# Early products of the recurrent branch from split halves, with part of the first gate columns inside the modulation

### Which function is being tuned?

```python
m_lat = jnp.split((s_lat @ w_mod[l] + b_mod[l])[:, None, :], N_MOD, axis=-1)
m_ctx = jnp.split(s_ctx @ w_mod[l] + b_mod[l], N_MOD, axis=-1)
hx = modulate(rmsnorm(x, norm_mix[l]), m_lat[0], m_lat[1])
hc = modulate(rmsnorm(ctx, norm_mix[l]), m_ctx[0], m_ctx[1])
qx, kx, vx, lx, lgx, bgx, cgx, ux, gx = split_cols(hx @ w_in[l])
qc, kc, vc, lc, lgc, bgc, cgc, uc, gc = split_cols(hc @ w_in[l])
...
lru_x, lru_c = lru_branch(lx, lgx, lc, lgc, lru_conv_w[l], lru_conv_b[l], ...)   # conv, two gates, scans, gelu(lgx)
...   # attention, short convolution, merge, residual
x = x + m_lat[5] * peer_ffn(hx, ...)    # 16 experts of 16384 for each of 8 heads, gathered rows
```

### Which lines change?

The early product is made from halves instead of float32: ScalarE and VectorE split the pieces in `E` into `wh` and `wl` (`early_high`, `early_low`). Two more pieces, the first turn's gate columns, are loaded into two more buffers `E` within the modulation rather than into the ring. Half of these gate columns' contraction tiles (0 to 7) are multiplied within and just behind the modulation (`early_gate`); the first recurrent turn then multiplies only parts 2 and 3. The early steps stand at other places, and some PSUM banks are exchanged.

```diff
-        E = [sb(f"e{i}", R_BR + i * HB, [P, HK, CW]) for i in (0, 1)]
+        E = [sb(f"e{i}", R_BR + i * HB, [P, HK, CW]) for i in range(4)]
...
-        EARLY_AT = {(3, 0): (0,), (3, 1): (1,), (3, 2): (2,), (3, 3): (3,), (4, 0): (4,), (4, 1): (5,), (4, 3): (6,),
-                    (5, 0): (7,), (5, 3): (8,), (6, 0): (9,), (6, 3): (10,), (7, 0): (11,), (7, 3): (12,)}
+        EARLY_AT = {(3, 2): (0,), (3, 3): (1,), (4, 0): (2,), (4, 2): (3,), (4, 3): (4,), (5, 0): (5,), (5, 2): (6,), (5, 3): (7,),
+                    (6, 0): (8,), (6, 2): (9,), (7, 0): (10,), (7, 2): (11,)}
+        GATE_AT = {(6, 3): (0, 1), (7, 1): (2, 3)}
+        MOD_BANKS = ((0, 1), (3, 5))
+        X_BANKS = (2, 6, 7)
...
             for i in range(1, LRU0 // RING + 1):
                 for n, s in enumerate(MOD_SLOTS):
                     sp.wait_ge(piece_used, 8 * (i - 1) + 2 * (n + 1))
-                    if i == MODS and s < 2:
+                    if i == MODS:
                         sp.sem_inc(arrived[s], 16)
                         continue
...
-                if i in (2, 3):
+                if i in range(2, 6):
                     sp.wait_ge(*P0.at(0, f"xT{KT - 1}"))
                     sp.dma_start(E[i - 2][:, :, :], a_stream[LRU0 + i - 2].rearrange("p (k n) -> p k n", n=CW)).then_inc(e_in[i - 2], 16)
...
             def early(k):
 
-                pe.wait_ge(e_in[k // HK], 16)
-                pe.wait_ge(*VV.at(k, "x"))
-                pe.wait_ge(*AH.at(k, "vc"))
+                p, kk = divmod(k, PIECE)
+                if kk == 0:
+                    pe.wait_ge(lo_done, p + 1)
+                pe.wait_ge(*VH.at(k, "lo_x"))
                 for blk in (0, 1):
-                    last = mm(ps[:, EARLY_BANK + blk, :], E[k // HK][:, k % HK, blk * P:(blk + 1) * P], xT[:, k, :],
-                              start=(k == 0), stop=(k == KT - 1))
+                    cols = slice(blk * P, (blk + 1) * P)
+                    for n, (w, part_) in enumerate(((wh[p], 0), (wh[p], 1), (wl[p], 0))):
+                        last = mm(ps[:, EARLY_BANK + blk, :].rearrange("p (s t) -> p s t", s=2), w[:, kk, cols], both[:, :, part_, k, :],
+                                  start=(k == 0 and n == 0), stop=(k == KT - 1 and n == 2), skip_group_check=True)
                 if k == KT - 1:
-                    last.then_inc(piece_used, 4)
+                    last.then_inc(piece_used, 6)
+                elif kk == PIECE - 1:
+                    last.then_inc(early_used, 1)
+
+            def early_gate(k):
+
+                p, kk = divmod(k, PIECE)
+                if kk == 0:
+                    pe.wait_ge(lo_done, SPLITS + p + 1)
+                for blk in (0, 1):
+                    for n, (w, part_) in enumerate(((wh[p], 0), (wh[p], 1), (wl[p], 0))):
+                        mm(ps[:, 2, blk * T:(blk + 1) * T], w[:, kk, blk * P:(blk + 1) * P], hx[part_][:, k, :],
+                           start=(k == 0 and blk == 0 and n == 0), stop=False, skip_group_check=True)
...
             for c in range(MODS):
                 mod_turn(c)
+            early(KT - 4)
+            rows_turn(MODS - 1)
             early(KT - 3)
-            rows_turn(MODS - 1)
+            for k in range(PIECE, 2 * PIECE):
+                early_gate(k)
             early(KT - 2)
             early(KT - 1)
...
-            with pe.Fori(0, NCH - 1) as j:
+            lru_turn(0, True, (2, 3))
+            with pe.Fori(1, NCH - 1) as j:
                 lru_turn(j, True)
...   # ScalarE
+            def early_high(p):
+
+                act.wait_ge(e_in[p // 2], 16)
+                if p == 2 * SPLITS - 1:
+                    act.wait_ge(piece_used, 2 * LRU0 + 6)
+                elif p >= SPLITS:
+                    act.wait_ge(early_used, p - SPLITS + 1)
+                fn(wh[p % SPLITS][:, :, :], E[p // 2][:, p % 2 * PIECE:(p % 2 + 1) * PIECE, :], ACT.Copy).then_inc(hi_done, 1)
...
-            for c in range(MODS):
+            for c in range(MODS - 1):
                 tiles(c)
-            act.sem_inc(hi_done, SPLITS)
-            split(LRU0, 0, 0, AHEAD - 1)
-            split(LRU0, 0, 0, 5)
+                if c in (1, 3, 5):
+                    early_high(c - 1)
+                    early_high(c)
+            early_high(6)
+            tiles(MODS - 1)
+            early_high(7)
...
-            split(LRU0, 0, 0, 6)
...
-            pads(0, 2 * LRU0 + 4, EARLY_BANK)
-            split(LRU0, 0, 0, 7)
+            pads(0, 2 * LRU0 + 6, EARLY_BANK)
...   # VectorE
             values_x(0)
+            tile_lows(0)
             mod_rows(1)
             for c in range(1, MODS - 1):
                 mod_cols(c)
                 values_x(c)
-                tile_lows(c - 1)
+                tile_lows(c)
+                if c == 5:
+                    early_low(4)
+                    early_low(5)
                 mod_rows(c + 1)
+                if c in (1, 3):
+                    early_low(c - 1)
+                    early_low(c)
+            early_low(6)
             mod_cols(MODS - 1)
             values_x(MODS - 1)
-            tile_lows(MODS - 2)
             tile_lows(MODS - 1)
-            dve.sem_inc(lo_done, SPLITS)
-            low(LRU0, 0, 0, 4)
-            low(LRU0, 0, 0, 5)
+            early_low(7)
             dve.wait_ge(*VH.at(KT - 1, "lo_x"))
-            dve.wait_ge(piece_used, 2 * LRU0 + 4)
+            dve.wait_ge(piece_used, 2 * LRU0 + 6)
             nc.vector.memset(pad[:, :, :, :], 0.0).then_inc(*VZ.inc("lru"))
...
-            low(LRU0, 0, 0, 6)
             taps(0, 0)
-            low(LRU0, 0, 0, 7)
             taps(0, 1)
```

More of the change, by code:

```diff
@@ L295, in build @@
         piece_used = sem("piece_used")
-        hi_done, lo_done = sem("hi_done"), sem("lo_done")
+        hi_done, lo_done, early_used = sem("hi_done"), sem("lo_done"), sem("early_used")
         apart_count = [sem("apart_dve"), sem("apart_pool")]
         par_in, con_in, xc_in, xs_in = sem("par_in"), sem("con_in"), sem("xc_in"), sem("xs_in")
-        e_in = [sem(f"e_in{i}") for i in (0, 1)]
+        e_in = [sem(f"e_in{i}") for i in range(4)]
         wg_in, x2_in, m_in = sem("wg_in"), sem("x2_in"), sem("m_in")
@@ L536, in mod_turn @@
             def mod_turn(c):
-                b = 2 * (c % 2)
                 if c >= 2:
@@ L544, in mod_turn @@
                         g = kk % (P // QUAD)
-                        last = mm(ps[g * QUAD:(g + 1) * QUAD, b + s // 2, 0:CW], sQ[:, s % 2 * HK + kk, :], W[s][:, kk, :],
+                        last = mm(ps[g * QUAD:(g + 1) * QUAD, MOD_BANKS[c % 2][s // 2], 0:CW], sQ[:, s % 2 * HK + kk, :], W[s][:, kk, :],
                                   start=(s % 2 == 0 and kk == g), stop=(s % 2 == 1 and kk + P // QUAD >= HK), skip_group_check=True)
@@ L553, in mod_turn @@
                         early(k)
+                    for k in GATE_AT.get((c, n), ()):
+                        early_gate(k)
             def rows_turn(c):
@@ L574, in x_turned @@
                     for t in range(4):
-                        last = nc.tensor.transpose(ps[:, 5 + k % 3, t * P:(t + 1) * P], xs[:, t, k * P:(k + 1) * P], ident)
+                        last = nc.tensor.transpose(ps[:, X_BANKS[k % 3], t * P:(t + 1) * P], xs[:, t, k * P:(k + 1) * P], ident)
                     last.then_inc(*P0.inc(f"xT{k}"))
             def early(k):
-                pe.wait_ge(e_in[k // HK], 16)
-                pe.wait_ge(*VV.at(k, "x"))
-                pe.wait_ge(*AH.at(k, "vc"))
+                p, kk = divmod(k, PIECE)
+                if kk == 0:
+                    pe.wait_ge(lo_done, p + 1)
+                pe.wait_ge(*VH.at(k, "lo_x"))
                 for blk in (0, 1):
-                    last = mm(ps[:, EARLY_BANK + blk, :], E[k // HK][:, k % HK, blk * P:(blk + 1) * P], xT[:, k, :],
-                              start=(k == 0), stop=(k == KT - 1))
+                    cols = slice(blk * P, (blk + 1) * P)
+                    for n, (w, part_) in enumerate(((wh[p], 0), (wh[p], 1), (wl[p], 0))):
+                        last = mm(ps[:, EARLY_BANK + blk, :].rearrange("p (s t) -> p s t", s=2), w[:, kk, cols], both[:, :, part_, k, :],
+                                  start=(k == 0 and n == 0), stop=(k == KT - 1 and n == 2), skip_group_check=True)
                 if k == KT - 1:
-                    last.then_inc(piece_used, 4)
+                    last.then_inc(piece_used, 6)
[9 more added lines that the diff above has]
+                           start=(k == 0 and blk == 0 and n == 0), stop=False, skip_group_check=True)
             pe.wait_ge(*V0_.at(0, "st"))
@@ L591, in _, with lru_turn @@
                 mod_turn(c)
+            early(KT - 4)
+            rows_turn(MODS - 1)
             early(KT - 3)
-            rows_turn(MODS - 1)
+            for k in range(PIECE, 2 * PIECE):
+                early_gate(k)
             early(KT - 2)
             early(KT - 1)
-            def lru_turn(j, more):
+            def lru_turn(j, more, gate_part=range(4)):
```

(25 more changed lines are left out.)

### What did one profiled run look like?

How to read it: one execution, slowest core, us unless ns; L and a number is a source line. 1 busy time by engine, 2 the same in 40 slices (tenths; PEclk the granted TensorE clock), 3 DMA queues, 4 the chain that set the end, 5 groups by cost and what they waited for, 6 DMA issues and landing times.

```text
span 2903.1 us, 30691 instructions
## 1 busy us (share of the span) xinstructions
PE 2586.2 (89%) x11045; PEld 1747.7 (60%) x11045; DVE 1908.0 (66%) x2610; ACT 944.1 (33%) x1299; POOL 557.4 (19%) x580
## 2 busy tenths in 40 slices
PE   6999999999999999999998997777878777777777
PEld 3588877888777899998887843333434322232332
DVE  3599996435766888886556766566555566565646
ACT  3577784433653433334444111111110111111110
POOL 0000000000000000000000554433333333333333
PEclk9999999999999999999999999999999999999999
DMA  9733335533328888886575999999999999999998
GB/s 395 286 111 120 118 121 203 188 132 140 112 83 345 312 317 334 340 337 222 210 289 223 405 421 422 421 421 422 421 421 421 422 421 421 421 421 421 421 421 341
DMA packets 126356, 901.77 MB, mean 311 GB/s; under 512 B 14000, under 2 KB 15536, under 8 KB 17200
## 3 DMA queue, kind: packets, MB, share of 16 engines
q0 software_dynamic: 82944, 604.02, 50.5%
q1 hardware_dynamic: 39136, 281.24, 25.8%
q10 hardware_dynamic: 4176, 15.21, 1.4%
HBM read 898.29 MB, written 2.13 MB: 310 GB/s over the span
## 4 chain that ended last, share of the span: by engine, by line
PE 53%; DMA 36%; DVE 5%; issue 4%; ACT 1%; POOL 0%; POOLq 0%; SPq 0%; DVEq 0%; ACTq 0%
DMA u<-in_peer_u,idx 32%; PE ps L487 13%; PE ps L530 8%; PE ps L532 8%; PE ps L531 8%; PE ps L502 5%; DVE u L1996 3%; DMA v<-in_peer_v,idx 2%; PE ps L893 2%; DMA w<-in_stream 2%; PE ps L605 2%; PE ps L916 2%; PE ps L722 1%; PE ps L705 1%; PE ps L545 1%
## 5 line engine op out<-in xcount | busy, mean ns | idle before, releaser
L916 PE MATMUL ps<-v,dg 128*128 128x512 f32 x1920 | 895.2, 615 | 252.0 <-DMA v<-in_peer_v,idx 211.9
L1996 DVE SCALAR_TENSOR_TENSOR u<-u,hN 128x2048 f32<-128x2048 f32 x256 | 586.6, 2292 | 460.9 <-DMA u<-in_peer_u,idx 459.9
L916 PEld LDWEIGHTS ps<-v,dg 128*128 128x128 f32 x1920 | 357.6, 194 | 784.2 <-issue 429.6
L1372 DVE TENSOR_TENSOR wl<-w,wh 128x1024 fp32r<-128x1024 f32 x424 | 514.9, 1222 | 347.8 <-ACT wh L1011 347.3
L1011 ACT ACTIVATE wh<-w 128x1024 fp32r<-128x1024 f32 x424 | 446.6, 1059 | 591.2 <-PE ps L532 400.2
L2102 POOL DMA_INDIRECT u<-in_peer_u,idx x256 | 255.5, 998 | 933.9 <-DVE u L1996 558.6
L487 PE MATMUL ps<-both,wh 128*128 128x256 f32 x2048 | 372.0, 284 | 0.5 <-DVE wl L1372 0.4
L1311 ACT ACTIVATE dg<-con,wt 128x128 f32<-128x128 f32 x240 | 92.7, 399 | 808.7 <-PE ps L916 803.7
L487 PEld LDWEIGHTS ps<-both,wh 128*128 128x128 f32 x2048 | 320.0, 192 | 4.9 <-issue 3.3
L487 PE MATMUL ps<-both,wl 128*128 128x256 f32 x1024 | 289.8, 283 | 0.0
L2112 POOL DMA_INDIRECT v<-in_peer_v,idx x256 | 267.6, 1045 | 99.7 <-issue 85.6
(11 more groups left out here) (289 smaller groups left out, 2732.1 us busy)
## 6 DMA issues: line engine op xcount, KB each, us to landing
w<-in_stream SPq DMA_DIRECT2D x256, 1024.0 KB, 4.9
mr<-in_wmod POOLq DMA_DIRECT2D x64, 1024.0 KB, 7.0
wg<-in_gates ACTq DMA_DIRECT2D x8, 512.0 KB, 3.3
wx<-in_stream SPq DMA_DIRECT2D x4, 1024.0 KB, 8.6
u<-in_peer_u,idx POOLq DMA_INDIRECT x256
v<-in_peer_v,idx POOLq DMA_INDIRECT x256, 18.0
xs<-in_ctx SPq DMA_DIRECT2D x1, 2048.0 KB, 8.6
xs<-in_x SPq DMA_DIRECT2D x1, 2048.0 KB, 13.1
```

What stands on the lines that cost most here:

```text
L916: last = mm(ps[:, b, :], dg[:, k % 4, :], V[n % NV][:, b * 512:(b + 1) * 512], start=(k == 0), stop=(k == TOPK - 1))
L1372: tt(wl[p % SPLITS][:, :, :], W[s][:, q * PIECE:(q + 1) * PIECE, :], wh[p % SPLITS][:, :, :].bitcast(F32), ALU.subtract)\
L1996: stt(U[n % NU][:, :], U[n % NU][:, :], 1.0, hN[t][:, :], ALU.mult, ALU.mult, accum_out=dot[:, t, k:k + 1])\
```

### What were the times without the change?

| what | before |
|---|---|
| median of 3 runs | 2901.98 us (2900.48 to 2902.48) |
| profiled execution: its time, its span | 2905.19 us, 2903.1 us |
| granted TensorE clock, mean of the span | 0.988 |
| TensorE busy | 2586.2 us (89%) |
| VectorE busy | 1908.0 us (66%) |
| ScalarE busy | 944.1 us (33%) |
| loaded from HBM | 898.29 MB, 310 GB/s over the span |

### What was expected?

Loads and TensorE were taken to limit in turns, then TensorE after the last modulation piece. 2.4 us later and 4.3 us earlier gave about 2 us saved: 2900 us, range 2895.5 to 2904.5 us.

### Did it help?

Run time stayed within half a per cent, up by 0.15%.

The changed kernel takes 2906.97 us (median of 22 runs, 2902.96 to 2911.03) against 2902.91 us for the kernel before (22 runs, 2899.93 to 2905.9). The ratio is 1.0015 with a 95% interval of 1.0008 to 1.0021: slower by about 4 us, where 2 us less were forecast.

What follows compares the result with a forecast made beforehand.

Steps and rivals of the forecast that it cites:

- The loads recover 2.6 us, and the 2 MB more cost 5.0 us: Modulation loads: 2.6 us regained between 60 and 80 us; two more 1.05 MB pieces before the last piece cost 5.0 us.
- Net, the last piece comes about 2.4 us later: End of the modulation loads: the last modulation piece, at about 103.8 us before, comes about 2.4 us later.
- The early steps end as long after the last piece as now: Behind the last modulation piece: four of eight gate steps fill a wait, so the early steps' end keeps its distance.
- The chain of split, pad and taps gives back about 1.5 us: After the last early step: gate products find their taps about 7.3 us later, remaining gate half takes 5.8; 1.5 us lost.
- The way to a slower kernel that was named: The 2.6 us not regained and the split, pad, gate weights and taps chain ending 3 us later: about 2905 us.
- behind it 1.8 us were saved instead of 4.3: Behind the last modulation piece: 5.8 us of gate products go, about 1.5 us is given back; 4.3 us earlier.

### Why was the prediction wrong?

The main cause of the measured outcome: making the early products from halves, at their new places, saves 5.6 us, and the gate part that came with it, half of the first turn's gate columns within the modulation and 2 MB more loaded there, costs 9.8 us. With the halves alone the kernel took 2897.15 us, with both parts 2906.97 us, before the change 2902.9 us. In the traces the first context-and-latent product lies 10.7 us apart in these two kernels. About 4.8 us of this are the loads, 5.3 us TensorE's extra work, waits and low clock in the last two modulation turns, 1.7 us the four gate steps behind these turns, less the wait that they fill, and 4.6 us a serial chain behind the last early step; against this stand the 5.8 us of gate columns saved.

- **The loads recover 2.6 us, and the 2 MB more cost 5.0 us.** Right in size. With float32 steps TensorE held up the loads between 60 and 80 us (365 GB/s); with halves they ran at 422 GB/s, and with the halves alone the last modulation product started 2.9 us earlier (100.83 instead of 103.77 us). With the 2 MB loaded but no gate step within the modulation it started at 105.64 us, 4.8 us later than with the halves alone.
- **"Net, the last piece comes about 2.4 us later."** This is the step that failed first. It took the last piece's arrival for the time at which TensorE multiplies it, as was true before, when TensorE waited 1.01 us for that piece. The arrival itself came out as forecast: the piece landed at 106.3 us, about 2.5 us later than before. TensorE, however, multiplied it at 110.97 us, 4.7 us after it had landed and 7.2 us later than before (103.77 us). It was level with the loads up to the seventh turn's first product: 89.02 us, against 86.88 us before, 2.1 us later. The two turns from there took 21.9 us, where they took 17.4 us with the gate steps put behind the modulation: the four gate steps of that stretch take 3.2 us, TensorE waited 1.8 us for the gate piece's halves, and its first products after a wait for the load ran 1.7 us longer at the low clock, less some 2 us of waits for loads that went away. The prediction priced the four gate steps that fill the wait behind the last piece, but put the other four, inside the last two turns, with their wait and the clock, at nothing. Against the changed kernel, putting the gate steps behind the modulation brought the last product 5.3 us earlier and the time down by 2.1 us; loading the second gate piece behind the last modulation piece brought the time down by 3.6 us.
- **The early steps end as long after the last piece as now.** Right, 10.5 us and 10.4 us, but this was a loss unseen: with the halves alone it was 8.8 us, since the four early steps behind the last product take about 6.0 us from halves where they took 7.3 us in float32. The four gate steps put in between take 2.9 us, more than the wait that they fill (0.9 us with the halves alone).
- **The chain of split, pad and taps gives back about 1.5 us.** Right in kind, too small. VectorE's first four taps, for which the gate products wait, were done 7.5 us after the last early step, close to the 7.3 forecast. But the gate weights, whose load is issued only when the pad has been cleared, landed 5.1 us after their issue, and the gate products started 8.7 us after the last early step: 2.9 us of idle TensorE. And the clock fell: it was granted at 0.83 on average from 130 to 140 us, and the same eight products took 5.40 us instead of 3.44. In sum 4.9 us were given back where 1.5 were forecast. With the pad cleared and the gate weights loaded ahead of the last modulation columns, the kernel took 2901.89 us, 5.1 us less, as before the change.
- **The way to a slower kernel that was named**, 2905 us, had the late gate weights right and the unregained 2.6 us wrong; it lay near the measured 2906.97 us by luck, since one of its two reasons did not come about and the late TensorE, which did, was not among them.

In sum: 2 us saved were forecast. The last product came 4.8 us later than counted (7.2 instead of 2.4), and behind it 1.8 us were saved instead of 4.3, 2.5 us less (the chain gave back 3.4 us more than forecast, but the gate columns before, with a wait ahead of them, had taken 12.5 us and not 11.5). Together that makes 5.3 us lost, and 5.4 us were measured at the first context-and-latent product.

Not tried: the halves and the gate part with all three changes together, the pad and gate weights early, the gate steps behind the modulation and the second piece late. What the runs show one by one does not tell whether a gate part can beat the halves alone. Nor was float32 tried at the new places of the early steps, so how much of the 5.6 us the halves bring and how much the places is open.

### What carries over to other kernels?

Work that is moved into a stage bound by loads is free only up to the slack of each turn, and on an engine with program order it also brings its waits into that order: compare the turn's own products, waits and loads, not the stage's sum. Ask for a piece not only when it lands but when the engine comes to it. When the work that hid a serial chain is shortened, add up that chain to the last transfer, its issue included, and look whether its first links still need to wait. A change of two parts is best timed in parts: here a gain of 5.6 us lay under a loss.

### What did the runs show of the hardware?

Short waits were dear twice. After TensorE had sat idle for 2.94 us ahead of the gate products, these took 5.40 us instead of 3.44, with a granted clock of 0.83 between 130 and 140 us; without the idle time the clock was 1.00 there. After waits of 2.1, 2.3 and 2.4 us for loads, in turns in which it was busy for 7.4 to 7.7 us of 10, the first products at 89 us took 1.73 us instead of 1.00, with a granted clock of 0.87 between 90 and 100 us. In the kernel with the gate steps behind the modulation, a wait of 2.28 us at the same place, in a stretch in which it was busy for 7.5 us of 10, left the clock at 1.00, so neither the wait nor the busy share tells it by itself. The stretches of the changed kernel:

```profile
90.00:100.00 10.00, 8.82 (x76) 5.02 (x68) 3.33 (x10) 4.20 (x8) 0.00 (x0) 0.87 1.01 419
...
130.00:140.00 10.00, 9.84 (x29) 6.03 (x30) 8.52 (x10) 7.46 (x10) 0.00 (x0) 0.83 0.31 106
```

The levels are 1.2 and 2.4 GHz; both groups of slow products lie partly at the lower. The Trainium skill, "TensorE: Matmul & The Clock Gate", section "Part 1: The HAM clock gate", says that the engine falls back to the lower of the two when it idles. The trace agrees for the gate products, which follow 2.94 us of idle time and take 1.57 times as long; at 89 us (1.73 times as long) TensorE had not been idle for more than 2.4 us at a time.

A piece queued ahead of a turn's loads delays them by about its transfer: the first loads of the turns behind an extra piece stood 10.3, 11.5 and 11.2 us in the chain of the changed kernel (the last two are shown); in the last three turns of the kernel with the halves alone, with no such piece ahead, they stood 8.7 to 8.9 us.

```profile
64.87 11.53 DMA w<-in_stream
...
77.66 11.22 DMA w<-in_stream
```

The Trainium skill, "DMA: Bandwidth & Descriptors", section "Queues, rings and completion order", says that each engine takes a ring's descriptors in order. The loads of 11.5 and 11.2 us agree: they took 2.3 to 2.8 us longer, and a piece of 1.05 MB takes 2.5 us at 420 GB/s.
